# The gate, the output projection and the routing in the state-space stage's token order

**Profiler page.** One profiled execution on the slowest core, in us unless ns is written; L12 is line 12 of the kernel. 1 busy time (PEld: TensorE's weight loads), 2 busy tenths in 40 slices (PEclk: granted clock), 3 DMA queues, 4 the chain that ended last, 5 costly groups with the idle time before them and its releaser, 6 DMA issues. The chain is left out here.

```text
span 2213.5 us, 32062 instructions
## 1 busy us (share of the span) xinstructions
PE 1998.6 (90%) x10153; PEld 1675.2 (76%) x10154; DVE 1418.5 (64%) x2372; ACT 1068.2 (48%) x1589; POOL 534.9 (24%) x641
## 2 busy tenths in 40 slices
PE   6999999886798989979996699999999999999970
PEld 5888888785687878868885588888888888888860
DVE  4675688466797877955556775675568755546344
ACT  4332211234377787753223364665567655545433
POOL 2000111142000000010000254454445545344430
PEclk9999999998899999989998699999999999999995
DMA  8665986834345232024445587797889978567637
GB/s 252 218 224 203 306 303 222 254 153 105 104 107 124 53 92 68 1 84 155 145 134 197 192 313 280 254 329 276 283 273 386 352 268 304 187 230 239 216 85 313
DMA packets 170121, 458.37 MB, mean 207 GB/s; under 512 B 19872, under 2 KB 69104, under 8 KB 144432
## 3 DMA queue, kind: packets, MB, share of 16 engines
q1 hardware_dynamic: 122896, 285.30, 37.4%
q0 software_dynamic: 31008, 138.37, 20.5%
q10 hardware_dynamic: 16128, 33.56, 4.3%
HBM read 342.08 MB, written 115.10 MB: 207 GB/s over the span
## 5 line engine op out<-in xcount | busy, mean ns | idle before, releaser
L2258 DVE TENSOR_TENSOR w_down_lo<-w_down_raw,w_down_hi 128x2048 fp32r<-128x2048 f32 x64 | 144.1, 2289 | 124.7 <-ACT w_down_hi L2195 124.7
L2258 DVE TENSOR_TENSOR w_gate_lo<-w_gate_raw,w_gate_hi 128x2048 fp32r<-128x2048 f32 x63 | 141.6, 2289 | 39.1 <-ACT w_gate_hi L2195 32.7
L2342 PE MATMUL m_bank<-w_down_hi,hidden_T_hi 128*128 128x512 f32 x392 | 160.4, 409 | 6.8 <-DVE w_down_lo L2258 6.8
L2321 PE MATMUL m_bank<-w_gate_hi,rows_T_hi 128*128 128x512 f32 x392 | 156.4, 399 | 6.4 <-DVE rows_T_lo L2263 3.9
L2321 PE MATMUL m_bank<-w_up_hi,rows_T_hi 128*128 128x512 f32 x392 | 158.8, 405 | 0.0
L2322 PE MATMUL m_bank<-w_gate_lo,rows_T_hi 128*128 128x512 f32 x392 | 156.2, 399 | 0.0
L2323 PE MATMUL m_bank<-w_gate_hi,rows_T_lo 128*128 128x512 f32 x392 | 156.1, 398 | 0.0
L2258 DVE TENSOR_TENSOR w_up_lo<-w_up_raw,w_up_hi 128x2048 fp32r<-128x2048 f32 x64 | 146.2, 2288 | 15.1 <-ACT w_up_hi L2195 15.1
L2343 PE MATMUL m_bank<-w_down_lo,hidden_T_hi 128*128 128x512 f32 x392 | 155.4, 396 | 0.0
L2323 PE MATMUL m_bank<-w_up_hi,rows_T_lo 128*128 128x512 f32 x392 | 154.8, 395 | 0.0
L2322 PE MATMUL m_bank<-w_up_lo,rows_T_hi 128*128 128x512 f32 x392 | 154.5, 394 | 0.0
(11 more groups left out here) (430 smaller groups left out, 5304.4 us busy)
## 6 DMA issues: line engine op xcount, KB each, us to landing
w_gate_raw<-in_w_gate_dram SPq DMA_DIRECT2D x64, 1024.0 KB, 7.0
w_down_raw<-in_w_down_dram POOLq DMA_DIRECT2D x64, 1024.0 KB, 8.4
w_up_raw<-in_w_up_dram SPq DMA_DIRECT2D x64, 1024.0 KB
hT_d<-hT_parts SPq DMA_DIRECT2D x32, 512.0 KB, 5.0
hT_parts<-hT_d SPq DMA_DIRECT2D x32, 512.0 KB, 8.7
k_parts<-kT_d SPq DMA_DIRECT2D x64, 256.0 KB, 7.9
u_tok<-in_x_dram SPq DMA_DIRECT2D x16, 512.0 KB, 4.9
qT_d<-qk_out ACTq DMA_DIRECT2D x32, 256.0 KB, 3.6
```

The costliest lines, as they stand in the source:

```text
L2258: dve.tensor_tensor(wlo[w][:, halves[i]], raw[w][:, halves[i]], whi[w][:, halves[i]], ALU.subtract).then_inc(lo_done[w], 1)
L2321: pe.matmul(to[:], xh[:, k], whi[w][:, c], start=k == 0, stop=False)
L2342: pe.matmul(DN[h][:], hh[:, k], whi[2][:, part(k)], start=k == 0, stop=False)
```

**Timings so far.**

| what | value |
|---|---|
| median of three runs | 2211.47 us |
| the profiled execution | 2215.13 us |
| its span, first to last instruction | 2213.5 us |
| mean granted TensorE clock | 0.955 |
| TensorE busy | 1998.6 us (90%) |
| VectorE busy | 1418.5 us (64%) |
| ScalarE busy | 1068.2 us (48%) |
| GpSimd busy | 534.9 us (24%) |

**Reference program.**

```python
h = rmsnorm(x, norm_attn)
q, k, v, u = split(h @ w_in)                  # 512 columns each
attn_out = diff_attention(q, k, v, ...)       # 4 heads, causal, two softmax maps per head
# S5: 32 channel groups, a 64-dim complex state each, scanned over the positions
y = gelu(Re(C @ states) + d_skip * u)         # (2048, 512)
y = y * sigmoid(y @ w_glu + b_glu)            # the gate
ssm_out = rmsnorm(y, ssm_gain)
x = x + concat([attn_out, ssm_out]) @ w_out   # the output projection
h = rmsnorm(x, norm_moe)
# top-1 of 4 expert groups, top-2 of its 8 experts, tokens sorted by expert into blocks of 128
x = x + hier_moe(h, ...)
return rmsnorm(x, norm_final)
```

**Change tried.** In the gate, group n now goes to columns n*128 to n*128 + 127 of `yT`: the tokens stay in the S5 stage's order. So 512 columns are four groups, and unit 4*t waits for the first 4*(t + 1) groups. Six groups (`AHEAD`) are turned before unit 0 and one beside each of units 0 to 9. ScalarE copies groups 1, 3 and all from 6 on, VectorE 0, 2, 4 and 5. `ssmT` has four tiles, one per 512 tokens; the first lies at 128 KiB, where k's third chunk was, so `EARLY` is 2, and v of head 0 moves from 20 to 24 KiB.

The output projection takes its tile i in the same order, the tokens h*1024 + 8*m + j of group i: `oT` is read at every eighth column (`tile_columns`), and rows of x, `x1` and `h2` at every eighth row (`tile_rows`). The routing's token numbers (`pair`) follow from another iota, and the gates' store has longer pieces.

```diff
-EARLY = 3
+EARLY = 2
...
-        self.first_v = tile("v_first", [P, NT, VD], 20)
+        self.first_v = tile("v_first", [P, NT, VD], 24)
...
-    HALF = CH
+    AHEAD = 6
...
-        ssmT = at("ssmT", [P, 2, 4, BANK], 0)
-        ssm_st = [sem(f"ssmT_stored{i}") for i in range(2)]
+        ssmT = [at(f"ssmT{t}", [P, 4, BANK], kib) for t, kib in enumerate((128, 0, 8, 16))]
+        ssm_st = sem("ssmT_stored")
...
-        by_act = lambda n: n % 8 in (1, 4, 7)
+        by_act = lambda n: n >= AHEAD or n in (1, 3)
...
-        part = lambda t, n: t[:].rearrange("p k (h m j) -> p k h m j", h=2, j=CH)[:, :, n // CH, :, n % CH]
+        part = lambda t, n: t[:, :, n * P:(n + 1) * P]
...
(ScalarE; TensorE has the same two edits around its products)
-                for n in range(HALF):
+                for n in range(AHEAD):
                     columns(n)
...
-                    if n < 4:
-                        columns(HALF + 2 * n)
-                        columns(HALF + 2 * n + 1)
+                    if AHEAD + n < NT:
+                        columns(AHEAD + n)
...
(VectorE)
-                for n in range(HALF):
+                for n in range(AHEAD):
                     columns(n)
                     if n >= 2:
                         columns_lo(n - 2)
-                columns_lo(HALF - 2)
-                columns_lo(HALF - 1)
+                columns_lo(AHEAD - 2)
+                columns_lo(AHEAD - 1)
...
-                    if t >= 2 and oc == 0:
-                        dve.wait_ge(ssm_st[t % 2], 16)
-                    dve.tensor_scalar(ssmT[:, t % 2, oc], z[:, n % 2], gg[:, oc:oc + 1], None, ALU.mult).then_inc(scaled, 1)
+                    dve.tensor_scalar(ssmT[t][:, oc], z[:, n % 2], gg[:, oc:oc + 1], None, ALU.mult).then_inc(scaled, 1)
...
+                    if AHEAD + n < NT:
+                        columns_lo(AHEAD + n)
...
(TensorE)
-                    if n % 8 == 0:
-                        pe.wait_ge(hi_done, HALF * (n // 8 + 1))
-                        pe.wait_ge(lo_done, HALF * (n // 8 + 1))
+                    if oc == 0:
+                        pe.wait_ge(hi_done, 4 * (t + 1))
+                        pe.wait_ge(lo_done, 4 * (t + 1))
...
(attention, GpSimd)
-                pool.tensor_copy(begin.mh[:, 0, 0:HEADS - 1], oT[:, 0:HEADS - 1, 0:P]).then_inc(begin.hi_step, 1)
+                pool.tensor_copy(begin.mh[:, 0, 0:HEADS - 1], tile_columns(oT[:, 0:HEADS - 1], 0)).then_inc(begin.hi_step, 1)
...
(output projection)
-                    sp.dma_start(x[:, i % 2], a["x"][0, i * P:(i + 1) * P]).then_inc(x_in[i % 2], 16)
+                    sp.dma_start(x[:, i % 2], tile_rows(a["x"][0], i)).then_inc(x_in[i % 2], 16)
...
-                    act.activation(mh[:, i % 2, 0:4], oT[:, :, i * P:(i + 1) * P], ACT.Copy).then_inc(mh_done, 1)
+                    act.activation(mh[:, i % 2, 0:4], tile_columns(oT[:], i), ACT.Copy).then_inc(mh_done, 1)
...
+def tile_columns(t, i):
+    return t.rearrange("p h (g m j) -> p h g j m", g=2, j=CH)[:, :, i // CH, i % CH]
+
+
+def tile_rows(t, i):
+    return t.rearrange("(g m j) n -> g j m n", g=2, j=CH)[i // CH, i % CH]
...
(RouteConstants.fill)
+        pool.wait_ge(self.step, 3)
+        pool.iota(ints[:, 0:NT], pattern=[[SEQ // 2, 2], [1, CH]], base=0, channel_multiplier=CH).then_inc(self.step, 1)
+        pool.wait_ge(self.step, 4)
...
(route)
-                sp.dma_start(d["gates"][0:2 * SEQ].rearrange("(t p k) o -> p t (k o)", p=P, k=2), gates[:]).then_inc(gates_st, 16)
+                sp.dma_start(d["gates"][0:2 * SEQ].rearrange("(g p e) o -> p g (e o)", g=2, p=P), gates[:].rearrange("p (g j) k -> p g (j k)", g=2)).then_inc(gates_st, 16)
```

More of the change, by code:

```diff
@@ L1100, in _ @@
                             sp.dma_start(shared.k[rows, KSLOTS - 1 - c, p], part_of("kT", p, c)).then_inc(shared.first_qk_in[c], 16)
-                sp.wait_ge(yT_psum, 2 * HALF)
+                sp.wait_ge(yT_psum, NT)
                 sp.dma_start(shared.first_v[:], d["v"].rearrange("(t p) c -> p t c", p=P)[:, :, 0:VD]).then_inc(shared.first_v_in, 16)
@@ L1104, in _ @@
                     sp.wait_ge(scaled, 4 * (t + 1))
-                    sp.dma_start(d["ssmT"][:, :, t * BANK:(t + 1) * BANK], ssmT[:, t % 2]).then_inc(ssm_st[t % 2], 16)
-                for i in range(2):
-                    sp.wait_ge(ssm_st[i], 32)
+                    sp.dma_start(d["ssmT"][:, :, t * BANK:(t + 1) * BANK], ssmT[t][:]).then_inc(ssm_st, 16)
+                sp.wait_ge(ssm_st, 64)
             @block.gpsimd
@@ L1618, in _ @@
                         sp.wait_ge(x1_done, 2 * (t + 1))
-                        sp.dma_start(d["x1"][t * P:(t + 1) * P], x1[:, t % 2]).then_inc(x1_st[t % 2], 16)
+                        sp.dma_start(tile_rows(d["x1"][0:SEQ], t), x1[:, t % 2]).then_inc(x1_st[t % 2], 16)
                         sp.wait_ge(h2_done, t + 1)
-                        sp.dma_start(d["h2"][t * P:(t + 1) * P], h2[:, t % 2]).then_inc(h2_st[t % 2], 16)
+                        sp.dma_start(tile_rows(d["h2"][0:SEQ], t), h2[:, t % 2]).then_inc(h2_st[t % 2], 16)
                 for s in range(2):
@@ L1633, in mix_hi @@
                     if i == 0:
-                        act.activation(mh[:, 0, HEADS - 1:4], oT[:, HEADS - 1:4, 0:P], ACT.Copy).then_inc(mh_done, 2)
+                        act.activation(mh[:, 0, HEADS - 1:4], tile_columns(oT[:, HEADS - 1:4], 0), ACT.Copy).then_inc(mh_done, 2)
                         return
@@ L1698, in mix_lo @@
                         dve.wait_ge(mh_done, 2)
[L1699 removed]
+                        dve.tensor_tensor(ml[:, 0, HEADS - 1:4], tile_columns(oT[:, HEADS - 1:4], 0), mh[:, 0, HEADS - 1:4], ALU.subtract).then_inc(ml_done, 2)
                         return
                     dve.wait_ge(mh_done, 2 * i + 1)
[L1702 removed]
+                    dve.tensor_tensor(ml[:, i % 2, 0:4], tile_columns(oT[:], i), mh[:, i % 2, 0:4], ALU.subtract).then_inc(ml_done, 1)
                     dve.wait_ge(mh_done, 2 * i + 2)
@@ L1857, in fill @@
         pool.tensor_scalar(self.spare_pair[:], ints[:, NT:NT + 1], 2.0, 1.0, ALU.mult, ALU.add).then_inc(self.step, 1)
-        pool.wait_ge(self.step, 6)
+        pool.wait_ge(self.step, 7)
         pool.iota(ints, pattern=[[1, P]], base=0, channel_multiplier=0).then_inc(self.step, 1)
-        pool.wait_ge(self.step, 7)
+        pool.wait_ge(self.step, 8)
         pool.tensor_copy(self.count[:], ints).then_inc(self.step, 1)
-        pool.wait_ge(self.step, 8)
+        pool.wait_ge(self.step, 9)
         pool.tensor_scalar(self.thr[:], self.count[:, 0:NT], float(P), None, ALU.mult).then_inc(self.step, 1)
@@ L1865, in fill @@
                            base=0, channel_multiplier=-1).then_inc(self.step, 1)
-        pool.wait_ge(self.step, 10)
+        pool.wait_ge(self.step, 11)
 def route(nc, ident, ones, logits, const, ids, gate_ids, meta, store, a, d):
```

2 lines of the change are left out of this document (1 added, 1 removed).

**Estimate beforehand.** Read stage by stage: the gate loses time to two TensorE waits on VectorE; TensorE bounds the projection. Gate 9.9 + 4.0 + 3.0 + 0.4 - 0.8 = 16.5, less 0.4 for the projection, 16.1: from 2211.47 to 2195.4 us, range 2190 to 2202.

**Effect.** Change in run time: -0.78%.

The changed kernel takes 2195.93 us (median of four runs, 2191.55 to 2198.56) against 2213.42 for the kernel before beside it: ratio 0.9922, 95% interval 0.9907 to 0.9938, some 14 to 21 us less. The forecast was 2195.4. The profiled execution took 2196.05 (span 2194.5) against 2215.13 (2213.5).

What follows compares the result with a forecast made beforehand.

Steps and rivals of the forecast that it cites:

- hole: Gate, TensorE waiting ahead of the first sums of squares because VectorE had fallen behind: it goes, 4.0 us less.
- The start: Gate, first product: it comes 9.9 us earlier, at 520.3 instead of 530.19; bounds 6.5 to 11.2.
- Four groups are six: Gate's start: VectorE's queue order makes the first product wait for six turned groups, not four; included in the sum.
- The rival's other half: Gate's start: first product waits for the splits of all six groups, 1.4 us more, 2196.8; chance within the forecast's 0.79.
- The pace after it: Gate after its first product: VectorE at 3.01 us per unit stays just under TensorE's 3.11 and does not fall behind.
- slow stretch: Gate, fifteen products at the low clock behind the TensorE wait: 6.38 us becomes 3.39, 3.0 less.
- the wait of 0.36: Gate, TensorE's wait ahead of the second sums of squares: it goes too, counted as 0.4 us in the sum.
- Rival 1: Gate: stride is not what slows copies, they stay at 1.1 us; gain only 9.9, 2201.6 us; chance 0.09.
- Rivals 2 and 3: Attention: chunk 2 lands late, 5 to 6 lost, 2201, chance 0.05; projection: bound by slow row transfers, 2240, chance 0.03.
- The projection: Output projection: strided reads of `oT` cost only tile 0's two operations on the path, 0 to 0.5 us, 0.4 taken.
- GpSimd's strided reads: Output projection: two GpSimd operations reading `oT` strided end later but cost 0 us, bounds 0 to 1.

**Why the prediction was right.**

**The total** came out within 0.5 (2195.4 forecast, 2195.93 measured), and that closeness is in part luck. Gate and projection by the traces give 14.3 where the sum has 16.1. The medians differ by more than either: 17.5, and 16.6 and 19.6 on the two other chips, each known to some 3 us. So 2 to 5 us of the total stand in no stretch that the change touches, and what they are stays open. And the forecast started from 2211.47, the median of three runs; with a fourth it is 2213.42. The mechanism, no hole and an earlier first product, is what the traces show.

**The start** is the term that was mis-sized: 9.9 forecast, 7.2 measured. Copies (0.69 against 0.62 taken) account for 0.3. The 2.4 that the ramp's delay gives back account for nearly all the rest. The prediction took 4 x 0.69 for the splits and left out that VectorE and GpSimd meet. The earlier trace rows had the hint, 6.27 us of GpSimd in the stretch 514 to 530, and the trace of the kernel before shows the meeting itself, a scattered split of 1.92 beside the cast, where one away from the ramp takes 1.07:

```profile
517.31 1.92 DVE L1159 TENSOR_TENSOR yT_lo<-yT,yT_hi 128x512 fp32r<-128x512 f32 x1 [0.40 <-ACT yT_hi L1131]
```

```profile
516.41 1.89 POOL L1116 CAST alibi<-alibi 128x2048 f32<-128x2048 int32 x1
```

The Trainium skill (SBUF — State Buffer, SBUF: two separate sides) has the rule: VectorE and GpSimd share one pair of ports that is locked for a whole instruction, and VectorE wants it with two operands in SBUF, against a GpSimd operation that reads SBUF. The trace agrees: splits stood still until cast or select had ended; the split at 513.63, begun first, was not stretched, and the cast took 2.42 instead of the 1.89 that it took with VectorE idle; the copy out of PSUM at 516.54 and the product at 549.89 beside the iota were not touched. The bounds of the term (6.5 to 11.2) held it.

**Four groups are six**, said there and shown: with the splits first the start is 0.6 shorter beside the ramp, and 0.9 without it (6.40 to 5.49). The rival's other half, a wait for the splits of all six, did not come.

**The pace after it**: hole, slow stretch and the wait of 0.36 went as forecast; 7.6 against 6.6. The 1 us has three parts. The sums take 0.81 (541.22 to 542.03), not the 1.2 taken: 0.4 more. Before, the transposes beside unit 3 took 1.65 (545.35 to 547.00), not 0.79, since TensorE waited for VectorE's copies there as well:

```profile
546.59 0.66 PE L1206 MATMUL g_bank<-ident,u_tok 128*128 128x128 f32 x4 [0.29 <-DVE yT L1151]
```

That is 0.9 more, which the prediction left out. Against it, eight of the first gaps are low after and six or seven before: 0.3 less. The hole stood behind the sixth unit (unit 5), not the eighth; its length is as the prediction has it.

**How the terms share the gain** was not worked out there, and is not as its list suggests. Contiguous copies alone take 10.4 from the stage, the new order with scattered copies 84.46 - 72.60 = 11.9, both 14.7; at the clock of the trace before, about 12, 12 and 15. Either removes the hole, since either lets VectorE keep up. The terms add up only along one path of edits.

**Rival 1** (copies stay at 1.1) was priced at 6.2 and costs 2.9: start 2.8 where 3.4 was forecast, pace 0.1 instead of 2.8. The price of 2.8 took VectorE at 3.39 in every unit; one unit in four has no addition, and there it caught up. Rivals 2 and 3 did not come: unit 8 waits for nothing, the tiles stay at 11.80. (That the DMA engines were free during the gate was not so at its start, 0.77 busy over 514 to 530 in the earlier trace rows; nothing came of it.)

**The projection**: 0.4 forecast, 0.2 measured by the wait ahead of its first product. **GpSimd's strided reads**: 15% and 9% longer, neither the 86% of the stretched price nor the half per element that the Trainium skill (GPSIMD Engine Reference, Performance pitfalls for Q7 kernels) gives; the measurement decides.

**What to carry to other kernels.**

When a stall is sized from durations of uncontended rows, look at every engine that is busy in the same stretch: an elementwise operation of VectorE beside one of GpSimd can last until that has ended. Move the GpSimd work to where VectorE is idle, or where it has several units' time to catch up: ahead of unit 0 it cost the first product 2.4, beside unit 0 nothing, beside unit 10 a wait of 0.75. A first product waits for everything queued ahead of its last input on the producing engine, so put what it does not need behind. Read an engine's time per unit over a whole period of units, since one that has less to do can make up the lag of the others. And edits that relieve the same queue don't add: undo each alone before giving it a share.

**What the runs showed of the hardware.**

The low level at the start of the gate's products does not follow the wait ahead of them. In three executions of the same changed kernel, with starts of 8.82 and 8.83, the low gaps of unit 0 are eight, eight and all eleven; with a start of 6.40 none is low, with 6.41 all eleven, and with 5.49 all eleven in one kernel and none in the other. What decides it was not found.

VectorE's scaling with one operand in SBUF, 0.48 alone, also stood still beside the cast: 2.12 in the row at 551.23.
